# Up pass of a gated block: high weights against high and low activations in one matmul of 512 columns

**Trace summary.** The page is one execution under the profiler, slowest core; times in us unless marked ns, Lnnn a source line. Parts: engine busy times, 40 slices in busy tenths (PEclk is TensorE's granted clock), DMA queues, the critical chain, the costliest instruction groups (busy, mean ns, idle before and its releaser), DMA issues.

```text
span 2659.4 us, 37274 instructions
## 1 busy us (share of the span) xinstructions
PE 2593.4 (98%) x14068; PEld 2253.5 (85%) x14068; DVE 1663.9 (63%) x1673; ACT 1155.3 (43%) x1437; POOL 443.2 (17%) x320
## 2 busy tenths in 40 slices
PE   7999999999999999999989999999997999999998
PEld 6888878888888888888879999999996788888886
DVE  5436844433233332242377887787787899999996
ACT  4333354312233222232356565556554455555555
POOL 1000010000000000000002223223222343434343
PEclk9999999999999999999989999999998999999999
DMA  4222322222222222234335655665569565445651
GB/s 173 91 83 81 108 84 97 95 95 79 95 79 79 79 95 95 95 116 145 119 111 187 208 199 178 206 207 178 194 210 336 207 233 198 174 183 218 237 206 79
DMA packets 247374, 394.39 MB, mean 148 GB/s; under 512 B 8832, under 2 KB 156880, under 8 KB 238864
## 3 DMA queue, kind: packets, MB, share of 16 engines
q1 hardware_dynamic: 243024, 378.17, 41.4%
q0 software_dynamic: 3344, 9.96, 1.1%
q10 hardware_dynamic: 944, 5.42, 0.5%
HBM read 326.28 MB, written 67.11 MB: 148 GB/s over the span
## 4 chain that ended last, share of the span: by engine, by line
PE 69%; issue 24%; POOL 3%; DMA 2%; DVE 1%; ACT 1%; POOLq 0%; DVEq 0%; ACTq 0%; SPq 0%
PE stream L1536 15%; PE stream L1538 15%; PE stream L1537 15%; PE aux L1840 4%; PE aux L1841 4%; PE aux L1842 4%; PE stream L1841 3%; PE stream L1842 3%; PE stream L1840 3%; POOL hs L577 1%; POOL hs L580 1%; DMA d<-in_w_mlp_down 1%; DMA sums_d<-hlo 1%; PE aux L1722 1%; DMA xt<-in_x 0%
## 5 line engine op out<-in xcount | busy, mean ns | idle before, releaser
L1039 DVE TENSOR_TENSOR wlo<-raw,whi 128x2048 fp32r<-128x2048 f32 (+1 forms) x113 | 258.1, 2284 | 542.1 <-ACT whi L636 542.0
L1536 PE MATMUL stream<-uhi,whi 128*128 128x512 f32 (+1 forms) x1312 | 511.7, 390 | 0.8 <-ACT rx L708 0.8
L1537 PE MATMUL stream<-ulo,whi 128*128 128x512 f32 (+1 forms) x1312 | 508.2, 387 | 0.0
L1538 PE MATMUL stream<-uhi,wlo 128*128 128x512 f32 (+1 forms) x1312 | 507.9, 387 | 0.0
L636 ACT CAST whi<-raw 128x2048 fp32r<-128x2048 f32 (+1 forms) x113 | 215.4, 1906 | 535.2 <-PE stream L1538 534.0
L600 POOL TENSOR_TENSOR hh<-hh,dn_tmp 128x512 f32<-128x512 f32 x124 | 237.0, 1931 | 371.8 <-ACT dn_tmp L958 371.8
L1536 PEld LDWEIGHTS stream<-uhi,whi 128*128 128x128 f32 (+1 forms) x1312 | 245.6, 187 | 52.2 <-issue 2.6
L1538 PEld LDWEIGHTS stream<-uhi,wlo 128*128 128x128 f32 (+1 forms) x1312 | 245.5, 187 | 50.3
L1537 PEld LDWEIGHTS stream<-ulo,whi 128*128 128x128 f32 (+1 forms) x1312 | 245.6, 187 | 49.4 <-issue 1.0
L1804 PE MATMUL stream<-shi,uwhi 128*128 128x256 f32 x896 | 255.3, 285 | 9.3 <-DVE slo L1314 9.3
L1805 PE MATMUL stream<-slo,uwhi 128*128 128x256 f32 x896 | 255.1, 285 | 0.0
(11 more groups left out here) (252 smaller groups left out, 5109.5 us busy)
## 6 DMA issues: line engine op xcount, KB each, us to landing
raw<-in_w_in SPq DMA_DIRECT2D x80, 1024.0 KB, 4.9
d<-in_w_mlp_down SPq DMA_DIRECT2D x64, 1024.0 KB, 8.1
dsum<-sums_d SPq DMA_DIRECT2D x56, 1024.0 KB, 8.3
up_a<-in_w_mlp_up SPq DMA_DIRECT2D x32, 1024.0 KB, 6.1
up_b<-in_w_mlp_up SPq DMA_DIRECT2D x32, 1024.0 KB, 8.6
sums_d<-hhi SPq DMA_DIRECT2D x32, 896.0 KB, 7.2
sums_d<-hlo SPq DMA_DIRECT2D x32, 896.0 KB, 9.0
raw<-in_w_out SPq DMA_DIRECT2D x16, 1024.0 KB, 5.0
```

The costliest lines, as they stand in the source:

```text
L1039: V.tensor_tensor(wlo[slot][:, 0:width], raw[slot][:, 0:width], whi[slot][:, 0:width].bitcast(F32), ALU.subtract).then_inc(s.lo_ready, 1)
L1536: T.matmul(dst, ah, bh, start=first and k == 0, stop=False)
L1537: T.matmul(dst, ah, bl, start=False, stop=False)
L1538: ins = T.matmul(dst, al, bh, start=False, stop=last and k == n - 1)
```

**Old kernel.**

- profiled execution: 2661.11 us, span 2659.4 us
- mean granted TensorE clock: 0.989
- PE busy: 2593.4 us (98%)
- VectorE busy: 1663.9 us (63%)
- ScalarE busy: 1155.3 us (43%)
- GpSimd busy: 443.2 us (17%)
- up pass: 1364.3 us to about 2012 us

**Computes.**

```python
u = rms_norm(h, norm_mlp_g[l])                    # 512 tokens x 2048
h = h + jnp.square(jax.nn.relu(u @ w_mlp_up[l])) @ w_mlp_down[l]   # 2048 -> 8192 -> 2048
```

**Modification.** The high and low parts of the activations' sums lie side by side, so the high weights meet both in one matmul of 512 columns: the left half of the bank gets high x high, the right half high x low. The low weights still take 256 columns, into the left half. Every copy out of a bank becomes two steps: ScalarE copies the right half (`up_right`), VectorE adds the left half (`whole`, `up_snap`). Outputs that are read from a bank take two adds. The Relu of c21 is an operation of its own. The third state's (U3) halves are added by VectorE behind the next pair's first weight sum (`up_e`) and ahead of its first low part.

```diff
@@ up_act (ScalarE)
-            a, c = up_bank(u, 0)[:, 0:HALF], up_bank(u, 1)[:, 0:HALF]
-            a_old = up_bank(u + 1, 0)[:, 0:HALF]
+            a, c = up_bank(u, 0)[:, HALF:S], up_bank(u, 1)[:, HALF:S]
+            a_old = up_bank(u + 1, 0)[:, HALF:S]
...
-                    nc.scalar.copy(snap["U3"][:], a_old).then_inc(s.up_snap, 1)
+                    nc.scalar.copy(snap["U3"][:], a_old).then_inc(s.up_right, 1)
                 if j == 3 and not first:
-                    nc.scalar.activation(c21[:], a_old, ACT.Relu).then_inc(s.up_snap, 1)
+                    nc.scalar.copy(c21[:], a_old).then_inc(s.up_right, 1)
                 if j == 4:
                     act.wait_ge(s.up_c, 3 * i + 1)
-                    nc.scalar.copy(snap["P1"][:], a).then_inc(s.up_snap, 1)
+                    nc.scalar.copy(snap["P1"][:], a).then_inc(s.up_right, 1)
...
@@ hid_act (ScalarE)
             act.wait_ge(s.up_snap, 5 * i + 5)
+            nc.scalar.activation(c21[:], c21[:], ACT.Relu).then_inc(s.up_relu, 1)
             if begun:
                 act.wait_ge(s.hs_add, 4 * i)
+            act.wait_ge(s.up_relu, 2 * i + 2)
             nc.scalar.activation(h21[:], c21[:], ACT.Square).then_inc(s.up_sq, 1)
-            act.wait_ge(s.up_relu, i + 1)
@@ up_dve (VectorE), j == 0
                     add(0, up_e[:], b11, b12)
+                    if not first:
+                        whole(i - 1, 4, u - 1)
...
+                if j >= 4:
+                    whole(i, j - 4, u)
+                if j == 3 and not first:
+                    whole(i - 1, 6, u - 1)
                 dve.wait_ge(s.up_hi, n + j + 1)
                 V.tensor_tensor(uwlo[k][:], parts[j], uwhi[k][:].bitcast(F32), ALU.subtract).then_inc(s.up_lo, 1)
@@ hid_out (VectorE)
+            V.tensor_tensor(up_out[:, x, 0:HALF], b[:, 0:HALF], snap[part][:], op).then_inc(s.up_half, 1)
+            if j == 2:
                 V.tensor_tensor(up_out[:, 2, 0:HALF], snap["Q5"][:], snap["U3"][:], ALU.subtract).then_inc(s.up_c, 1)
+            dve.wait_ge(s.up_half, 2 * i + j // 2 + 1)
+            V.tensor_tensor(up_out[:, x, 0:HALF], up_out[:, x, 0:HALF], b[:, HALF:S], ALU.add).then_inc(s.up_c, 1)
+
+        def whole(i, k, u):
+
+            part = (snap["P1"], snap["Q5"], snap["U2"], None, snap["U3"], None, c21)[k][:]
+            dve.wait_ge(s.up_right, 5 * i + {0: 1, 1: 2, 2: 3, 4: 4, 6: 5}[k])
+            V.tensor_tensor(part, up_bank(u, k)[:, 0:HALF], part, ALU.add).then_inc(s.up_snap, 1)
@@ up_pe (TensorE)
-                    wh, wl, sh, sl = uwhi[k][:, q], uwlo[k][:, q], shi[q][:, j], slo[q][:, j]
-                    T.matmul(dst, wh, sh, start=opens and q == 0, stop=False, skip_group_check=not opens)
-                    T.matmul(dst, wh, sl, start=False, stop=False, skip_group_check=not opens)
-                    ins = T.matmul(dst, wl, sh, start=False, stop=q == KP - 1, skip_group_check=not opens)
+                    wh, wl, hl, sh = uwhi[k][:, q], uwlo[k][:, q], ssum[q][:, :, j], shi[q][:, j]
+                    if q:
+                        T.matmul(dst[:, 0:HALF], wl, sh, start=False, stop=False, skip_group_check=True)
+                    ins = T.matmul(both, wh, hl, start=opens and q == 0, stop=q == KP - 1, skip_group_check=True)
+                    if q == 0:
+                        T.matmul(dst[:, 0:HALF], wl, sh, start=False, stop=False, skip_group_check=True)
                 ins.then_inc(s.up_mm, 1)
```

More of the change, by code:

```diff
@@ L176, in __init__ @@
         self.up_mm = nc.alloc_semaphore("up_mm")
+        self.up_right = nc.alloc_semaphore("up_right")
+        self.up_half = nc.alloc_semaphore("up_half")
         self.up_snap = nc.alloc_semaphore("up_snap")
@@ L259, in hybrid_block @@
     hs = [at(f"hs{k}", 190 + 7 * k, [P, 7, HALF], F32) for k in range(2)]
-    sum_at = [(112, 119), (126, 133), (176, 183), (48, 80), (56, 88), (64, 96), (72, 104), (32, 39)]
-    shi = [at(f"shi{k}", a, [P, 7, HALF], F32R) for k, (a, _) in enumerate(sum_at)]
-    slo = [at(f"slo{k}", b, [P, 7, HALF], F32R) for k, (_, b) in enumerate(sum_at)]
+    sums_near = {k: at(f"sums{k}", kb, [P, 2, 7, HALF], F32R) for k, kb in ((0, 112), (1, 126), (2, 176), (7, 32))}
+    sums_far = at("sums_far", 48, [P, 2, 4, 8, HALF], F32R)
+    ssum = [sums_near[k][:] if k in sums_near else sums_far[:, :, k - 3, 0:7] for k in range(8)]
+    shi, slo = ([v[:, c] for v in ssum] for c in range(2))
     up_a = [at("up_a0", 0, [P, 8, 256], F32), at("up_a1", 144, [P, 8, 256], F32)]
@@ L850, in sum_hi @@
             act.wait_ge(s.st_add, 4 * k + 4)
-            nc.scalar.copy(shi[k][:], hs[k % 2][:]).then_inc(s.st_hi, 1)
+            nc.scalar.copy(shi[k], hs[k % 2][:]).then_inc(s.st_hi, 1)
         def squares(c):
@@ L883, in up_act @@
                     act.wait_ge(s.up_c, 3 * i)
-                    nc.scalar.copy(snap["U3"][:], a_old).then_inc(s.up_snap, 1)
+                    nc.scalar.copy(snap["U3"][:], a_old).then_inc(s.up_right, 1)
                 if j == 3 and not first:
-                    nc.scalar.activation(c21[:], a_old, ACT.Relu).then_inc(s.up_snap, 1)
+                    nc.scalar.copy(c21[:], a_old).then_inc(s.up_right, 1)
                 if j == 4:
                     act.wait_ge(s.up_c, 3 * i + 1)
-                    nc.scalar.copy(snap["P1"][:], a).then_inc(s.up_snap, 1)
+                    nc.scalar.copy(snap["P1"][:], a).then_inc(s.up_right, 1)
                 if j == 5:
                     act.wait_ge(s.up_c, 3 * i + 3)
-                    nc.scalar.copy(snap["Q5"][:], c).then_inc(s.up_snap, 1)
+                    nc.scalar.copy(snap["Q5"][:], c).then_inc(s.up_right, 1)
                 if j == 6:
                     act.wait_ge(s.up_c, 3 * i + 2)
-                    nc.scalar.copy(snap["U2"][:], a).then_inc(s.up_snap, 1)
+                    nc.scalar.copy(snap["U2"][:], a).then_inc(s.up_right, 1)
                 if j < len(hooks):
@@ L970, in dn_act @@
                     act.wait_ge(s.up_c, 3 * PAIRS)
-                    nc.scalar.copy(snap["U3"][:], up_bank(3, 0)[:, 0:HALF]).then_inc(s.up_snap, 1)
+                    nc.scalar.copy(snap["U3"][:], up_bank(3, 0)[:, HALF:S]).then_inc(s.up_right, 1)
                 if first and m == 3:
-                    nc.scalar.activation(c21[:], up_bank(3, 0)[:, 0:HALF], ACT.Relu).then_inc(s.up_snap, 1)
+                    nc.scalar.copy(c21[:], up_bank(3, 0)[:, HALF:S]).then_inc(s.up_right, 1)
                 if m == 2 and not first:
@@ L1313, in sum_lo @@
             dve.wait_ge(s.st_hi, k + 1)
-            V.tensor_tensor(slo[k][:], hs[k % 2][:], shi[k][:].bitcast(F32), ALU.subtract).then_inc(s.st_lo, 1)
+            V.tensor_tensor(slo[k], hs[k % 2][:], shi[k].bitcast(F32), ALU.subtract).then_inc(s.st_lo, 1)
         def out_sums(i):
@@ L1371, in hid_out @@
         def hid_out(i, u, j):
+            dve.wait_ge(s.up_mm, 7 * i + 8 + j)
+            x, part, op = ((0, "P1", ALU.add), None, (1, "U2", ALU.subtract))[j]
+            b = up_bank(u, 3 + j)
+            dve.wait_ge(s.up_snap, 5 * i + {0: 1, 2: 4}[j])
             if j == 0:
-                dve.wait_ge(s.up_mm, 7 * i + 8)
-                dve.wait_ge(s.up_snap, 5 * i + 1)
                 dve.wait_ge(s.up_sq, 2 * i + 2)
[L1377 to L1381, removed]
-                V.tensor_tensor(up_out[:, 2, 0:HALF], snap["Q5"][:], snap["U3"][:], ALU.subtract).then_inc(s.up_c, 1)
+            V.tensor_tensor(up_out[:, x, 0:HALF], b[:, 0:HALF], snap[part][:], op).then_inc(s.up_half, 1)
+            if j == 2:
+                V.tensor_tensor(up_out[:, 2, 0:HALF], snap["Q5"][:], snap["U3"][:], ALU.subtract).then_inc(s.up_c, 1)
+            dve.wait_ge(s.up_half, 2 * i + j // 2 + 1)
[4 more added lines that the diff above has]
+            V.tensor_tensor(part, up_bank(u, k)[:, 0:HALF], part, ALU.add).then_inc(s.up_snap, 1)
         def hid_lo(i):
@@ L1477, in dn_dve @@
                     add(3, dn_e[hf][:], b11, b21)
+                if first and m in (1, 3):
+                    whole(PAIRS - 1, m + 3, 3)
                 dve.wait_ge(s.dn_hi, 14 * st + m + 1)
@@ L1799, in up_pe @@
                     pe.wait_ge(s.up_snap, 5 * i + {2: 1, 4: 3, 5: 2, 6: 4}[j])
-                dst = up_bank(u, j)[:, 0:HALF]
+                dst = up_bank(u, j)
+                both = dst[:].rearrange("p (c n) -> p c n", c=2)
                 opens = j in (0, 1, 3)
                 for q in range(KP):
-                    wh, wl, sh, sl = uwhi[k][:, q], uwlo[k][:, q], shi[q][:, j], slo[q][:, j]
-                    T.matmul(dst, wh, sh, start=opens and q == 0, stop=False, skip_group_check=not opens)
-                    T.matmul(dst, wh, sl, start=False, stop=False, skip_group_check=not opens)
-                    ins = T.matmul(dst, wl, sh, start=False, stop=q == KP - 1, skip_group_check=not opens)
+                    wh, wl, hl, sh = uwhi[k][:, q], uwlo[k][:, q], ssum[q][:, :, j], shi[q][:, j]
[4 more added lines that the diff above has]
```

(1 more changed line is left out.)

**Outcome.** Change in run time: +0.9%.

The changed kernel takes 2685.66 us (median of 4 runs, 2684.23 to 2687.33) against 2661.12 us for the kernel before in the same comparison: ratio 1.009, 95% interval [1.0077, 1.0102]. It is slower, and inside the predicted range. The profiled span is 2684.9 us at a mean granted clock of 0.991, where before had 2659.4 us and 0.989; the clock plays no part.

A forecast was written before the change was run, and what follows sets the result against it. A loop through VectorE's chain (15.4 us), products 6 and 0 (5.5) and handovers (about 0.3) was to bound the up pass, about 1.1 us longer per pair, +34 us over 31 pairs: 2695 us, range 2676 to 2713.

The forecast's parts named there:

- the reason given: Up pass: VectorE gets seven more 256-column adds per pair, 0.42 us each, two in TensorE's way; slower, chance 0.80.
- a loop through TensorE: Up pass: chain of 15.4 us, products 6 and 0 5.5, handovers about 0.3; 21.2 to 21.3 us per pair.
- the chain from P1's copy to the third state's sum: Up pass: 14.1 us before, 15.4 after the change, where products 1 to 5 fill only 13.9.
- The added parts: On that chain: Relu of c21 about 0.4 us, a second, dependent output add about 0.5, the third state's sum 0.4.
- the third state's sum ahead of product 6: Product 6 waits for this sum, made on VectorE behind the next pair's up_e add; loop about 1.1 us longer.
- the wait of product 2 for P1's sum: Second wait, as long: P1's sum stands behind the up_e add, and five new adds go ahead of it.
- TensorE was the only limit before: TensorE sets the up pass's pace; if still the limit, 224 products give back about 24 us: 2637 us.

**Why the prediction was right, and where it was not.**

**Slower, for the reason given: right.** The prediction said that the merged matmuls' gain would not arrive, because VectorE's new adds stand in front of TensorE. The main cause of the measured 24.5 us is these seven adds in VectorE's order. With all adds and the old 24 matmuls per product the kernel took 2685.9 us, with the new matmuls and no new adds 2662.4, with both 2685.7, with neither 2661.5 (all beside the same runs of the kernel before, except both, which stood beside 2661.1). The adds cost 24.4 us and the matmuls bring nothing in either company. With the adds cut to 8 columns 17.5 of the 24.5 us went away, so most of it is VectorE's time in them.

**The loop that sets the pair: another one than predicted.** The prediction drew a loop through TensorE: P1's copy, squares, GpSimd's sums, hhi, hlo, the third state's sum, then products 6 and 0. With its terms as measured that loop is about 20.6 us: 14.7 for the chain on VectorE, ScalarE and GpSimd, 5.6 for the two products, 0.3 for handovers. The pair took 20.9 us. What sets it is a loop with no matmul in it: 14.2 us from hlo to the end of P1's sum on VectorE, in which five of the seven adds stand; 5.0 us from there to hhi, in which GpSimd's first two sums of the squares each end 0.6 us behind a low part of VectorE; and 1.7 us to the next hlo. The old 24 matmuls, 0.08 us more per product, left these three parts and the time as they were. That the forecast came as near as 9 us is in part luck.

**The size: 2695 predicted, 2685.7 measured.** The pair was to grow from 20.15 to about 21.25 us and grew to 20.86. The term that was mis-sized is the chain from P1's copy to the third state's sum: 15.4 us predicted, 14.7 measured (1723.53 to 1738.20). The prediction took GpSimd's part over from before, 5.5 us in the pair that it counted, where it measured 4.5: VectorE now pauses during GpSimd's last two sums, and these then take 0.74 us instead of up to 1.8. The added parts came as forecast: the Relu of c21 0.44 us (1725.49 to the next start at 1725.93), the dependent add 0.45.

**Which wait ends last: the order was the other way round.** The prediction put the third state's sum ahead of product 6 first and called the wait of product 2 for P1's sum "as long", without a sum of its own. In the changed kernel P1's sum is the one that TensorE waits for, 30 times and 30.2 us in all; the third state's sum comes in time but for 3 pairs, about 0.3 us ahead of need. With P1's sum moved ahead of a weight sum the wait at product 2 vanished, product 6 waited 26 times, 40.6 us, for the third state's sum, and the kernel took 2710.7 us. The place of TensorE's wait changed, and the loop that causes it grew from 20.88 to 21.74 us.

**That TensorE was the only limit before: wrong, though the verdict did not hang on it.** The prediction had 2637 us if TensorE stayed the limit, counting 24 us for the matmuls. A product measured 2.80 us rather than 2.77 (2.88 before), worth 18 us. And the new matmuls alone gave nothing, since with them a loop without any matmul (hlo, VectorE's work behind it, GpSimd's sums, hhi) is 20.2 us long, just where TensorE's 20.16 had stood. With GpSimd's four sums moved to VectorE the same matmuls gave 2643.7 us. Full TensorE rows before the change said that TensorE was the limit, not how far off the next one was.

**What stays open.** The loop is read from rows. It adds up to the pair in four kernels with the full adds: 20.88 us in the change and with the old matmuls, 21.74 with P1's sum moved, alone or together with the third state's. No run took GpSimd's sums out of it with the adds in place. The 6 us that the kernel with the short adds took above the kernel before were not parted. The store of hlo landed in 10.8 us in place of 9.0, and the squares waited for it 6.9 us in all; in the pairs from 1560 us on hhi came 4.95 to 5.00 us behind P1's sum with this wait or without it.

**What to carry to other kernels.**

Before a faster bound engine is counted as a gain, close the loops that go round it: add up the rows from one operation to the same one a period later through the helping engines, and see how close they come to the bound engine's period. An engine that waits in every period need not be part of the loop that sets it: here 0.08 us more in each of TensorE's products did not move the time. A copy that becomes a copy and an add on an in-order engine is handed over at that engine's place in line, behind everything ahead of it, and the consumer sees that place besides the add's own 0.4 us. GpSimd's time on a chain is no constant: what fills VectorE's pauses can lengthen it.

**What was not expected of the hardware.**

A GpSimd subtraction of 128x256 took 0.74 us where VectorE paused and 1.2 to 3.3 us where VectorE was subtracting or adding at the time. In the kernel with the new matmuls alone it began at 1714.54 and took 3.32 us, while VectorE ran operations with both inputs in SBUF back to back until 1717.3; it ended 0.6 us after that, a little less than an undisturbed one lasts. The Trainium skill, page "SBUF — State Buffer", section "SBUF: two separate sides", says that VectorE and GpSimd share a pair of ports under an exclusive lock, which a VectorE operation with two SBUF inputs or a GpSimd operation holds for the whole instruction while the other blocks. The trace agrees: GpSimd's times go by where VectorE's operations end, and VectorE's subtraction that started at 1717.45 in that kernel took 1.50 us where its like take 1.22.

An order that serves the waiting engine can cost time elsewhere: P1's sum 1.1 us earlier on VectorE made the kernel 25 us slower, by taking away the pauses in which GpSimd was quick.
